# Two more weight tiles of the first feed-forward block written back to HBM as bf16

**Profile.** One profiled execution on the slowest core, in us unless ns is written; L12 is line 12 of the kernel. 1 busy time (PEld: TensorE's weight loads), 2 busy tenths in 40 slices (PEclk: granted clock), 3 DMA queues, 4 the chain that ended last, 5 costly groups with the idle time before them and its releaser, 6 DMA issues.

```text
span 1556.2 us, 26223 instructions; the slowest of 8 cores (1535.7 to 1556.2 us)
## 1 busy us (share of the span) xinstructions
PE 1465.0 (94%) x8107; PEld 688.9 (44%) x8258; DVE 905.8 (58%) x1845; ACT 559.2 (36%) x867; POOL 231.8 (15%) x329
## 2 busy tenths in 40 slices
PE   4959999978999999999999999999999999999997
PEld 2524444434444444444444444444444444444443
DVE  5645355345765576646855558555676567655533
ACT  4447422123432345233452334423353234523111
POOL 2322321110240103101030000300021010300000
PEclk9979999999999999999999999999999999999999
DMA  9986699987756754447543576337654475444652
GB/s 186 257 245 149 152 167 176 196 245 207 193 162 204 252 172 149 149 149 247 168 130 124 187 230 179 110 122 242 198 159 140 146 251 149 149 145 150 214 151 95
DMA packets 79943, 276.08 MB, mean 177 GB/s; under 512 B 10928, under 2 KB 11312, under 8 KB 79808
## 3 DMA queue, kind: packets, MB, share of 16 engines
q1 hardware_dynamic: 55728, 188.79, 38.0%
q0 software_dynamic: 23472, 85.01, 23.3%
q10 hardware_dynamic: 608, 0.60, 0.2%
HBM read 250.50 MB, written 41.94 MB: 188 GB/s over the span
## 4 chain that ended last, share of the span: by engine, by line
PE 80%; DMA 10%; issue 3%; DVE 2%; ACT 2%; SPq 2%; POOL 0%; DVEq 0%; ACTq 0%; POOLq 0%
PE ps L655 54%; PE ps L1318 17%; DMA h<-xin 3%; PE ps L915 3%; DMA wring<-wsc 3%; DMA wring<-wpack 1%; PE ps L646 1%; SPq L817 1%; DMA out<-h 1%; DMA rep<-vT 1%; PE ps L773 1%; DMA wsc<-wring 1%; PE ps L1220 0%; PE ps L943 0%; ACT xT L649 0%
## 5 line engine op out<-in xcount | busy, mean ns | idle before, releaser
L655 PE MATMUL ps<-x2T,wring 128*128 128x512 bf16 x2678 | 613.3, 382 | 22.6 <-DMA wring<-wsc 8.8
L655 PEld LDWEIGHTS ps<-x2T,wring 128*128 128x128 bf16 x2752 | 266.4, 98 | 345.4 <-issue 42.6
L1318 PE MATMUL ps<-wring,actT 128*128 128x512 bf16 x1284 | 293.4, 379 | 3.5 <-DMA wring<-wpack 1.6
L1296 ACT ACTIVATE ftmp<-ps 128x512 f32<-128x512 f32 x176 | 104.5, 595 | 304.0 <-PE ps L655 275.0
L1297 DVE SCALAR_TENSOR_TENSOR ftmp<-ftmp,ps 128x512 f32<-128x512 f32 x176 | 120.0, 685 | 156.9 <-ACT ftmp L1296 153.1
L1318 PEld LDWEIGHTS ps<-wring,actT 128*128 128x128 bf16 x1320 | 127.6, 98 | 150.0 <-issue 2.5
L655 PE MATMUL ps<-xT,wring 128*128 128x512 bf16 x720 | 163.8, 381 | 3.1 <-ACT xT L649 1.6
L1299 DVE SCALAR_TENSOR_TENSOR actT<-ftmp,ps 128x512 bf16<-128x512 f32 x176 | 120.1, 686 | 51.6 <-PE ps L655 48.2
L750 DVE SCALAR_TENSOR_TENSOR rep<-vT,wtap,rep 128x512 f32<-128x512 bf16 x180 | 134.6, 748 | 9.8 <-DVE rep L750 0.5
L655 PE MATMUL ps<-wring,yT 128*128 128x512 bf16 x502 | 115.8, 379 | 0.6
L655 PEld LDWEIGHTS ps<-xT,wring 128*128 128x128 bf16 x736 | 71.9, 98 | 89.6 <-issue 6.0
(11 more groups left out here) (206 smaller groups left out, 1351.6 us busy)
## 6 DMA issues: line engine op xcount, KB each, us to landing
wring<-wsc SPq DMA_DIRECT2D x318, 512.0 KB, 4.6
wring<-wpack POOLq DMA_DIRECT2D x52, 512.0 KB, 8.6
wsc<-wring POOLq DMA_DIRECT2D x38, 512.0 KB, 7.1
out<-h POOLq DMA_DIRECT2D x28, 512.0 KB, 7.3
h<-xin POOLq DMA_DIRECT2D x24, 512.0 KB, 10.8
rep<-vT SPq DMA_DIRECT2D x96, 102.0 KB, 2.2
h<-xin SPq DMA_DIRECT2D x8, 512.0 KB, 13.8
actT<-wpack POOLq DMA_DIRECT2D x6, 512.0 KB, 21.9
```

What stands on the lines that cost most here:

```text
L655: ins = e.matmul(pt_ap, lhsT=lhs(kc), rhs=rhs(kc), start=(kc == 0), stop=(kc == KC - 1))
L1296: P.add("act", lambda e: e.activation(out=th[:], in_=pg[:], func=AF.Tanh, scale=0.5), R=[Bpg], W=[Bth])
L1318: ins = e.matmul(ps[t][:], lhsT=actT[:, j, t * 128:(t + 1) * 128], rhs=wd3[:, j - 4 * s_, :], start=(j == 0), stop=(j == NJ - 1))
```

**Old kernel.**

- median of 3 runs (lowest, highest): 1565.23 us (1563.52, 1587.25)
- the profiled execution's own time: 1557.75 us
- its span on the slowest core: 1556.2 us
- TensorE matmul busy: 1465.0 us, 94%
- VectorE, ScalarE, GpSimd busy: 905.8, 559.2, 231.8 us
- chain of waits: matmul lines; DMA; issue: 80%; 10%; 3%
- DMA moved: 276.08 MB, mean 177 GB/s
- loads `wring<-wpack` (GpSimd queue): 52, 8.6 us median to landing
- loads `wring<-wsc` (SyncE queue): 318, 4.6 us median to landing
- stores `wsc<-wring` (GpSimd queue): 38, 7.1 us median to landing

**Reference program.**

```python
D_MODEL, BATCH, SEQ, D_FF = 1024, 16, 2048, 2816
def swiglu(x, w_gate, w_up, w_down):
    return (jax.nn.silu(x @ w_gate) * (x @ w_up)) @ w_down

h = jnp.concatenate([meta, x], axis=1)
u = rms_norm(h, norm_mix_g[l]) @ w_in[l]
...
h = h + jnp.concatenate([y_conv, y_gla], axis=-1) @ w_out[l]
h = h + swiglu(rms_norm(h, norm_ffn_g[l]), w_ffn_gate[l], w_ffn_up[l], w_ffn_down[l])
y = rms_norm(h, norm_final_g)
```

**Modification.** In the first feed-forward block the tiles with n = 6 and n = 7 (the fourth gate tile and the fourth up tile) are also stored after their cast. In the second block these two are then read as bf16 from `wsc` through the SyncE queue; their float32 loads and their stores in that block are gone. The number of stores stays the same, and two float32 loads of 1 MB become two bf16 reads of 512 KB.

```diff
                 P.add("pool", lambda e: e.dma_start(out=dst, in_=wpack[tile]), W=[B_], dkey=f"wp{sl}", after=after, extra=extra)
-                if r == 0 or n < 4 or n % 4 < 2 or uses[tile] > 1:
+                if r == 0 or n < 8 or n % 4 < 2 or uses[tile] > 1:
                     stored.add(tile)
```

**Outcome.** Faster: a run takes 0.58% less time than it did.

The changed kernel took 1556.08 us in the median, the kernel before on the same chip 1566.57 us: a ratio of 0.9942, with a 95% interval of 0.9924 to 0.9960. That is a gain of 0.0058 x 1566.57 = 9.1 us, where 5 us were forecast. The interval leaves out 1, and the gain is under 2%.

A forecast was written before the change was run, and what follows sets the result against it. The prediction took TensorE to bound the kernel, with brief stops for weights where the change acts. It summed 4.85 + 1.5 - 1.5, or about 5 us of 1565.2, to 1560 us, with a range of 1552 to 1568 us.

The forecast's parts named there:

- I expect most of both waits to go: 4.85 us: Start of second feed-forward block: TensorE's waits of 1.22 us (float32 tile) and 3.63 us (bf16 tile) mostly go, gaining 4.85 us.
- the 1.5 us set against it: Second block: about 1.5 us taken off the sum for waiting that moves to the next weight wait.
- The wait of 2.31 us in front of the transposes: At 368.52 us, where the next mixer's normalisation comes late: a part may go with sooner input loads; nothing was counted.
- The input loads were to go out 4 us sooner: Second block: input loads go out some 4 us sooner, so part of the 2.31 us wait may go.
- the weight store that was thought to hold it: Second block, store at 343.70 us: it held the in-order GpSimd queue for 4.01 us, with an input load behind it.
- The clock term of 1.5 us: Second block, behind the weight waits: 7.25 us of TensorE work at clock 0.79 takes 5.7 us at full clock, gaining 1.5 us.
- The added stores in the first block were charged nothing: First block: stores fall just after their tiles land, with DMA share 0.31 at 166 to 176 us, so no cost.
- The slower case that was named: Added stores hold up mixer arithmetic in the GpSimd queue, shift weight loads past 200 us: two more waits, about 1572 us.

**Why the prediction was right in its number and wrong in its mechanism.**

The forecast was 1560 us with a range of 1552 to 1568 us, and a gain of 5 us; 1556.08 us and 9.1 us were measured. The direction, the place (the start of the second block) and the size within a factor of two were right. The step that carried the sum was not: it counted on reads that would land sooner, and the time came with an order of the engines that it doesn't mention. That the number came near is luck in part, and the range was wide enough to hold no gain at all.

The main cause: the change let the list scheduler reorder the engines at the start of the second block, and this order pays only together with the earlier arrival of the two tiles. The new transfers under the old order took 1.0011 times the time before (0.9999 to 1.0022), the new order with the old transfers 1.0001 (0.9987 to 1.0015), and both together 0.9942 (0.9924 to 0.9960). With both, TensorE's waits at the start of the second block, for weights and in front of the next mixer's transposes, fall from 9.3 to 2.9 us in the median of the eight cores, and the block itself from 193.7 to 184.5 us.

Step by step:

- "I expect most of both waits to go: 4.85 us", the one for a float32 tile and the one for the bf16 tile behind it, because 1 MB of reads and 1 MB of stores leave the stretch. This step failed, and with it the 1.5 us set against it for what moves to the next weight wait: all of it moved. With the new transfers under the old order the weight waits were 5.1 us in the median of the cores, before 4.9 us. The wait for the float32 tile went, and the one for the fifth gate tile, which is the bf16 tile, grew in its place: that tile's read took 9.3 us with the new transfers and 10.1 us before, and 10.4 us in the full change, where TensorE waited only 0.90 us for it. The read was not made faster: the DMA engines were as full without those bytes (a share of 1.00, before 1.02), and the input loads landed sooner in the room. The scheduler had pulled the first matmuls on the fifth gate tile ahead of those on the fourth up tile, which in its plan landed at 321.3 us; read as bf16 it lands at 312.0 us there, the order changes, and 16 matmuls more cover the same read, to which the plan gives 5.1 us. With those matmuls, and the gate group ahead of them, put back in the changed kernel, and nothing else, TensorE waited 4.86 us there, and the kernel took 0.9991 times the time before (0.9973 to 1.0009).
- The wait of 2.31 us in front of the transposes, for which nothing was counted, belongs to a pair of 4.5 us that fell to 0.85 us. It was not the input's landing, as the prediction had it: with the new transfers alone the first normalisation began 15.4 us after the block's first output store instead of 22.6 us, and the pair stayed at 4.5 us. In the old order VectorE does the normalisation behind products that need TensorE's matmuls (8.14 us of waiting for one of them), and the transposes follow each other faster than the 3.0 us that it needs for each. With the transposes put close together again in the changed kernel, they waited 5.5 us, and the ratio was 0.9992 (0.9981 to 1.0003); that run also brings back 1.2 us of weight waits, so it doesn't price the transposes alone.
- The input loads were to go out 4 us sooner. Against the block's first output store the last went out at 346.29 - 331.45 = 14.8 us before and at 343.21 - 329.90 = 13.3 us after, 1.5 us sooner. Before, too, the output store of its buffer released it, after 2.04 us of idle time behind the weight store that was thought to hold it.
- The clock term of 1.5 us was right for its stretch: a mean of 0.79 at 350 to 358 us, so a part of it at 1.2 instead of 2.4 GHz behind the 3.63 us wait, became 1.00. The clock behind the transposes came on top, 0.88 at 366 to 380 us before and 1.00 after. Of the 9.2 us by which the block shrank, the waits make 6.4 us. The remaining 2.8 us may be the clock: for the work done in these two windows before, 7.25 x 0.21 + 11.47 x 0.12 = 2.9 us, an estimate that no run separates.
- The added stores in the first block were charged nothing. Added without any gain behind them, they cost 2.7 us (0.3 to 4.9 us), whose place no run shows. The slower case that was named, stores holding up the mixer's arithmetic, did not come: that arithmetic still waited for ScalarE.

The Trainium skill, "Perfetto Trace Analysis", section "Optimization Strategy", advises to find the gaps on the engine in question, the semaphore behind each, and then to make the dependency start sooner or complete faster. The trace agrees on finding the gap (3.63 us for one tile), but here what closed it was a later use, not an earlier landing. The Trainium skill, "DMA: Bandwidth & Descriptors", section "Issuing engines are not separate DMA queues", says that transfers issued from different engines run on the same 16 DMA engines and interleave. The trace agrees: bf16 reads through SyncE landed in 4.6 us in the median of the kernel before, and those of the fifth gate tile in 9.0 to 9.9 us, where GpSimd's input loads and output stores ran beside them and the DMA share was 1.00 to 1.02.

**What to carry to other kernels.**

When a list scheduler with a cost model makes the order, a change to one transfer is also a change to the order of every engine: compare the two built orders before adding up waits, and read a wait as landing time minus the time at which the order asks for the tile. Here the order was built on a read of 5.1 us where the traces show 9 to 10 us. A wait that ends is worth nothing if the next tile is asked for just as much too early: follow the engine on to the next load before counting the gain. And an order and a set of transfers can each be worthless alone, so try one half at a time before naming a cause.

**What the runs showed that was not expected.**

The waits at the start of the block are not additive. Early use of the fifth gate tile and close transposes each cost the changed kernel about 7 to 8 us of its block (191.4 and 192.4 against 184.5 us), while the whole old order costs it 9.4 us (193.9 us, with the new transfers).

The waits in front of the transposes are the same on nearly all cores and in all four kernels with the old order (2.2 and 2.3 us), while the weight waits there range from 3.6 to 5.8 us among the cores of the kernel before: the first come from work in a fixed order on VectorE, which goes by TensorE's own matmuls, while the second end when a read lands, and no run shows why that differs from core to core.
